# A decoder layer with its norms behind another tile's matmuls, and attention with queries on partitions beside both neighbouring feed-forwards

**Profile.** The page is one execution under the profiler, slowest core; times in us unless marked ns, Lnnn a source line. Parts: engine busy times, 40 slices in busy tenths (PEclk is TensorE's granted clock), DMA queues, the critical chain, the costliest instruction groups (busy, mean ns, idle before and its releaser), DMA issues.

```text
span 2057.6 us, 27492 instructions; the slowest of 8 cores (2055.2 to 2057.6 us)
## 1 busy us (share of the span) xinstructions
PE 1817.2 (88%) x8752; PEld 837.6 (41%) x8752; DVE 881.7 (43%) x1578; ACT 610.2 (30%) x1008; POOL 230.3 (11%) x478
## 2 busy tenths in 40 slices
PE   5989897998989997999988888979999868889796
PEld 2435443443435443443435343434444433334342
DVE  1244636224254525224244675441523557754415
ACT  1114323213133442313123344241221424442412
POOL 1101110111101111111101000111111100001010
PEclk9989998999999998999989999989999889999898
DMA  9978685999969557799977323959999552138592
GB/s 179 166 124 129 107 130 85 152 169 171 183 104 157 90 92 113 120 175 163 190 131 127 69 40 55 147 80 172 153 198 174 94 93 37 32 57 148 82 173 74
DMA packets 70953, 253.88 MB, mean 123 GB/s; under 512 B 7200, under 2 KB 11296, under 8 KB 70816
## 3 DMA queue, kind: packets, MB, share of 16 engines
q0 software_dynamic: 61760, 234.91, 70.3%
q1 hardware_dynamic: 9056, 17.22, 2.9%
HBM read 478.59 MB, written 8.39 MB: 237 GB/s over the span
## 4 chain that ended last, share of the span: by engine, by line
PE 79%; DVE 9%; issue 6%; ACT 4%; DMA 1%; DVEq 0%; ACTq 0%; POOL 0%; POOLq 0%
PE pb L282 63%; PE pb L301 5%; PE pb L385 3%; PE pb L476 2%; PE pb L452 2%; PE pb L478 2%; ACT PT L601 1%; DVE planes L737 1%; DVE xf L655 1%; DVE PT L794 1%; DVE acc L662 1%; PE pb L413 1%; DMA ring<-wpk 1%; PE pb L345 1%; ACT L556 1%
## 5 line engine op out<-in xcount | busy, mean ns | idle before, releaser
L282 PE MATMUL pb<-xb,ring 128*128 128x512 bf16 x4224 | 947.3, 382 | 38.8 <-DMA ring<-wpk 22.9
L282 PEld LDWEIGHTS pb<-xb,ring 128*128 128x128 bf16 x4224 | 413.7, 98 | 546.7 <-issue 67.3
L282 PE MATMUL pb<-hT,ring 128*128 128x512 bf16 x2176 | 476.8, 379 | 15.7 <-DVE hT L701 8.1
L861 POOL DMA_DIRECT2D ring<-wpk x400 | 211.7, 530 | 1455.7 <-PE pb L282 1118.8
L282 PEld LDWEIGHTS pb<-hT,ring 128*128 128x128 bf16 x2176 | 212.1, 98 | 275.3 <-issue 21.3
L701 DVE TENSOR_TENSOR hT<-scr,pb 128x512 bf16<-128x512 f32 x176 | 119.1, 687 | 468.6 <-PE pb L282 424.7
L601 ACT ACTIVATE PT<-pb 128x512 bf16<-128x512 f32 (+1 forms) x320 | 167.3, 533 | 261.4 <-PE pb L452 245.7
L578 ACT ACTIVATE scr<-pb 128x512 f32<-128x512 f32 x176 | 103.1, 598 | 410.4 <-PE pb L282 410.3
L301 PE MATMUL pb<-xb,ring 128*128 128x512 bf16 x384 | 101.7, 434 | 60.8 <-ACT xb L562 60.8
L655 DVE SCALAR_TENSOR_TENSOR xf<-pb,xf 128x512 f32<-128x512 f32 x96 | 66.2, 690 | 197.9 <-PE pb L282 197.9
L551 ACT ACTIVATE scr<-xf 128x512 f32<-128x512 f32 x84 | 53.1, 632 | 272.4 <-DVE xf L655 272.4
(11 more groups left out here) (66 smaller groups left out, 964.0 us busy)
## 6 DMA issues: line engine op xcount, KB each, us to landing
ring<-wpk POOLq DMA_DIRECT2D x304, 512.0 KB, 9.3
ring<-wpk POOLq DMA_DIRECT2D x64, 704.0 KB, 13.3
ring<-wpk POOLq DMA_DIRECT2D x32, 768.0 KB, 15.7
xf<-xT SPq DMA_DIRECT2D x4, 2048.0 KB, 34.1
outT<-xf SPq DMA_DIRECT2D x32, 256.0 KB, 9.6
xb<-xT POOLq DMA_DIRECT2D x4, 1024.0 KB, 18.9
cstf<-cst SPq DMA_DIRECT2D x1, 384.0 KB, 5.2
vecs<-vec SPq DMA_DIRECT2D x1, 48.0 KB, 1.9
```

Of the source, the lines that this page charges most:

```text
L282: ins = e.matmul(pbk[b][:, :], lhsT=ring[slot][:, k * stride + col0:k * stride + col0 + 128], rhs=rhs(k), start=(k == 0), stop=(k == nk - 1))
L861: e.dma_start(out=ring[slot][:, 0:SCH_F[p]], in_=src).then_inc(*landed("slot%d" % slot, gi))
```

**Timings so far.**

- median of 3 runs: 2060.88 us (2060.53 to 2063.43)
- profiled execution, slowest core: span 2057.6 us (cores 2055.2 to 2057.6)
- TensorE, matmul: 1817.2 us busy, 88%, x8752
- VectorE: 881.7 us busy, 43%
- ScalarE: 610.2 us busy, 30%
- weight DMA queue: 234.91 MB, its packets 70.3% of 16 engines' span
- mean granted TensorE clock: 0.956 to 0.959 of full speed

**Computes.**

```python
x = layer_norm(ALPHA * x + 0.5 * swiglu(x, ffn1_w_up[l], ffn1_w_down[l]), ln1_g[l], ln1_b[l])
mix = hybrid_mixer(x, ...)
x = layer_norm(ALPHA * x + mix, ln2_g[l], ln2_b[l])
x = layer_norm(ALPHA * x + 0.5 * swiglu(x, ffn2_w_up[l], ffn2_w_down[l]), ln3_g[l], ln3_b[l])

def hybrid_mixer(x, ...):
    q, k, v, h, g_b, g_c, gates = jnp.split(x @ w_in, SPLITS, axis=-1)
    y_attn = moba_attention(heads(q), heads(k), heads(v)) @ w_proj_attn
    y_conv = (g_b * short_conv(g_c * h, conv_w, conv_b)) @ w_proj_conv
    gate_attn, gate_conv = jnp.split(jax.nn.sigmoid(gates + b_gate), 2, axis=-1)
    return (gate_attn * y_attn + gate_conv * y_conv) @ w_out
```

**Change tried.**

- The program is one list (PLAN) that all engines walk. Its entries are groups of matmuls (U and D of the feed-forwards, K, Q, V, C for the convolution, GA and PP for gates and projections, W for the output), the steps of a row of attention, and the steps of a norm: sums (LM), shift (LR), and one LX for each of 8 chunks.
- The order is changed: beside attention of tile t stand feed-forward 2 of tile t-1 and feed-forward 1 of tile t+1, and each norm's steps stand between matmul groups of another tile or stage, all but the very last norm. xb is double, and xf is written to DRAM after the first norm and read again before the second.
- Attention has 128 queries on partitions. A row is one head and 128 queries: scores in pieces of 512 keys with the triangular mask added by a matmul, the row maximum on VectorE, the exponential on ScalarE with its sum, scaling by 1/sum on VectorE, turns of 128 x 128 on TensorE, copies of them by VectorE (the first eight) and ScalarE, and a product with V of 256 columns for two rows. The chosen blocks enter as a bias per block of 256 keys. There are no planes and no matmuls against ones for the denominator.
- Six of eight silu passes become tanh on ScalarE and one more operation on VectorE; the gates' sigmoid becomes tanh as well. Two operations of the convolution move from VectorE to ScalarE.
- Weights are packed into 110 equal panels of 16 blocks, the ring has seven slots, and the first xb comes in four pieces, from the queue of the weights.

All engines' code is rewritten. The core of it, with lines left out:

```diff
+def tanh_form(t, w):
+    return (t, w) not in ((0, 1), (3, 2))
...
+def row_pieces(t, s):
+    n = 128 * row_chunks(t, s)
+    return [(k, min(512, n - k)) for k in range(0, n, 512)]
...
+def turns_of(t, s):
+    n = row_chunks(t, s)
+    return [range(c, min(c + 8, n)) for c in range(0, n, 8)]
...
+def with_norm(units, t, li, at, step):
+    pieces = {at: [("LM", t, li)], at + 1: [("LR", t, li)]}
+    for c in range(8):
+        pieces.setdefault(at + 2 + c * step, []).append(("LX", t, li, c))
+    out = []
+    for i, x in enumerate(units):
+        out += pieces.pop(i, []) + [x]
+    for i in sorted(pieces):
+        out += pieces[i]
...
+def mixed(convs, ups):
+    out = []
+    convs, ups = list(convs), list(ups)
+    step = max(1, len(ups) // max(1, len(convs)))
+    while convs or ups:
+        out += convs[:1] + ups[:step]
+        convs, ups = convs[1:], ups[step:]
+    return out
...
+def fill_of(t):
...
+    if t == 0:
+        return mixed(convs, ups(1, 1, 8)) + downs(1, 1)
+    if t == 3:
+        return mixed(convs, ups(2, 2)) + downs(2, 2, 0, 8 - HELD)
+    out = mixed(convs[:12], ups(t - 1, 2)) + downs(t - 1, 2)
+    return out + with_norm(mixed(convs[12:], ups(t + 1, 1)), t - 1, 2, 2, 2) + downs(t + 1, 1)
...
+def stage_rows(t):
...
+    def turned(p, half):
+        return [("T",) + p + (half,), (("TD",) if half == 0 else ("TA",)) + p]
+    def product(p):
+        return [("PV", t, p[1], p[2] // 2), ("AO", t, p[1], p[2] // 2)] if p[2] % 2 == 1 else []
...
+    pending = []
+    for r, (h, s) in enumerate(rows):
+        mine = []
+        while fill and (done < total * (r + 1) / len(rows) or fill[0][0][0] == "L"):
+            done += weight.pop(0)
+            mine.append(fill.pop(0))
+        row = (t, h, s)
+        two = len(row_pieces(t, s)) > 2
+        k = max(1, (len(mine) + 1) // 3)
+        A, B, C = mine[:k], mine[k:2 * k], mine[2 * k:]
+        out += [("S",) + row + (0,), ("S",) + row + (1,), ("RM",) + row + (0,)]
+        if p:
+            out += [("SC",) + p]
+        out += [("RM",) + row + (1,)]
+        out += A + pending + [("EX",) + row + (0,)]
+        pending = []
+        if p:
+            out += turned(p, 0)
+        out += B + [("EX",) + row + (1,)]
+        if p and len(turns_of(t, p[2])) > 1:
+            out += turned(p, 1)
+        out += C
+        if p:
+            pending = product(p)
+        p = row
+    last = [[("SC",) + p] + pending, turned(p, 0), turned(p, 1) if len(turns_of(t, p[2])) > 1 else [], product(p)]
+    return out + fill, last
+def plan():
...
+    out = stage_ffn(0, 1)
+    out += with_norm([("U", 1, 1, j, u) for j in range(8) for u in range(2)], 0, 0, 3, 1)
+    for t in range(NT):
+        kqv = [("K", t, h) for h in range(NH)] + [("Q", t, h) for h in range(NH)]
+        kqv += [("V", t, i, sp) for i in range(4) for sp in range(2)]
+        if t >= 2:
+            kqv.append(("GS", t))
+        if t > 0:
+            kqv = with_norm(kqv, t - 1, 1, 3, 2)
+        out += kqv
+        rows, last = stage_rows(t)
+        out += [("X", t)] + rows + [("X", None)]
+        gp = [(k, t, c, u) for (k, c, u) in GP_ORDER]
+        tail = []
+        for x in last:
+            tail += x + [gp.pop(0)]
+        if t < 3:
+            gp = with_norm(gp, t + 1, 0, 0, 2)
+        out += tail + gp
+        out += [("W", t, n) for n in range(8)]
+    out += with_norm([("D", 2, 2, n) for n in range(8 - HELD, 8)], 3, 1, 1, 0)
+    out += with_norm([x for x in stage_ffn(3, 2)], 2, 2, 4, 2)
+    out += [("LM", 3, 2), ("LR", 3, 2)] + [("LX", 3, 2, c) for c in range(8)]
+    return out
+PLAN = plan()
...
+        xf = sb("xf", [128, 8 * T], F32)
+        xb = [sb("xb%d" % i, [128, 8, T], BF16) for i in range(2)]
+        hF = sb("hF", [128, NJ, T], BF16)
...
+            def up(t, w, j, u):
...
+                    freed = ("hid", t, w, j)
+                else:
+                    freed = ("gh", t, w, j) if tanh_form(t, w) else ("silu", t, w, j)
+                b, before = any_bank(unit, freed)
...
+            def scores(t, h, s, half):
...
+                q = qa[:, h, s * 128:(s + 1) * 128]
+                for p in score_halves(t, s)[half]:
...
+                    if p < len(pieces) - 1:
+                        e.matmul(pbk[b][:, 0:n], lhsT=q, rhs=kt(h)[:, k0:k0 + n], start=True, stop=True).then_inc(*sig("mm", *key))
+                    else:
+                        e.matmul(pbk[b][:, 0:n], lhsT=q, rhs=kt(h)[:, k0:k0 + n], start=True, stop=False, skip_group_check=True)
+                        e.matmul(pbk[b][:, n - 128:n], lhsT=identb[:], rhs=trineg[:], start=False, stop=True,
+                                 skip_group_check=True).then_inc(*sig("mm", *key))
...
+            def turn(t, h, s, half):
...
+                for i, c in enumerate(chunks):
+                    ins = e.transpose(pturn[:, i * 128:(i + 1) * 128], p[:, c * 128:(c + 1) * 128], identb[:])
...
+            def weighted(t, h, j):
...
+                    if len(turns_of(t, s)) > 1:
+                        e.wait_ge(*at("ta", t, h, s))
+                n = row_chunks(t, 2 * j + 1)
+                for c in range(n):
+                    q0 = 128 if c == n - 1 else 0
+                    ins = e.matmul(pbk[b][:, q0:256], lhsT=VV[:, c, h * 128:(h + 1) * 128], rhs=PT[:, c, q0:256],
+                                   start=(c == 0), stop=(c == n - 1), skip_group_check=True)
+                ins.then_inc(*sig("mm", *key))
...
+            def exps(t, h, s, half):
...
+                    c0 = k0 % 512
+                    b = negm[r % 2][:, 0:1] if t < 2 else bias[r % 2][:, blk:blk + 1]
+                    e.activation(out=P[r % 2][:, k0:k0 + n], in_=pbk[bank_of["S", t, h, s, p]][:, c0:c0 + n], func=AF.Exp,
+                                 bias=b, scale=1.0, accum_out=den[r % 2][:, i:i + 1]).then_inc(*sig("expp", t, h, s, i))
...
+            def up(t, w, j, u):
+                i = j % 3
+                if u == 0:
+                    if tanh_form(t, w):
+                        e.wait_ge(*at("silu", t, w, j))
+                        e.scalar_tensor_tensor(out=tb[i][:], in0=tb[i][:], scalar=1.0, in1=pbk[bank_of["U", t, w, j, 0]][:, :],
+                                               op0=ALU.add, op1=ALU.mult).then_inc(*sig("gh", t, w, j))
...
+            def row_max(t, h, s, half):
...
+                    b0, full = k0 // 256, w // 256
+                    if full:
+                        e.tensor_reduce(out=bm[i][:, b0:b0 + full], in_=pb[:, 0:full * 256].rearrange("p (a b) -> p a b", b=256),
+                                        axis=AX.X, op=ALU.max).then_inc(*sig("bmax", t, h, s, b0 + full - 1))
+                    if w % 256:
+                        e.tensor_reduce(out=bm[i][:, b0 + full:b0 + full + 1], in_=pb[:, full * 256:w],
+                                        axis=AX.X, op=ALU.max).then_inc(*sig("bmax", t, h, s, b0 + full))
...
+                sel = blkb[:, s * 8 + h, 0:nb]
+                e.wait_ge(*at("bmax", t, h, s, nb - 1))
+                e.tensor_tensor(out=bmk[i][:, 0:nb], in0=bm[i][:, 0:nb], in1=sel, op=ALU.add).then_inc(*sig("negm", t, h, s, 0))
+                e.wait_ge(*at("negm", t, h, s, 0))
+                e.tensor_reduce(out=negm[i][:, 0:1], in_=bmk[i][:, 0:nb], axis=AX.X, op=ALU.max,
+                                negate=True).then_inc(*sig("negm", t, h, s, 1))
+                e.wait_ge(*at("negm", t, h, s, 1))
+                e.tensor_scalar(out=bias[i][:, 0:nb], in0=sel, scalar1=negm[i][:, 0:1], scalar2=None,
...
+            def row_scale(t, h, s):
...
+                e.reciprocal(out=dsum[i][:, 1:2], in_=total).then_inc(*sig("psc", t, h, s, "rec"))
+                e.wait_ge(*at("psc", t, h, s, "rec"))
+                w = 128 * row_chunks(t, s)
+                e.tensor_scalar(out=P[i][:, 0:w], in0=P[i][:, 0:w], scalar1=dsum[i][:, 1:2], scalar2=None,
+                                op0=ALU.mult).then_inc(*sig("psc", t, h, s))
...
+            def turn(t, h, s):
+                n = len(turns_of(t, s)[0])
+                e.wait_ge(*at("mm", "T", t, h, s, 0))
+                e.tensor_copy(out=PT[:, 0:n, (s % 2) * 128:(s % 2) * 128 + 128],
+                              in_=pturn[:, 0:n * 128].rearrange("p (c q) -> p c q", q=128)).then_inc(*sig("td", t, h, s))
...
+            def spill_out(t):
+                    e.wait_ge(*at("xfn", t, 0, c))
+                    e.dma_start(out=spill[t][c], in_=norm_row(t, c)).then_inc(*landed("spw%d" % c, t))
+
+            def spill_in(t, after):
+                for c in range(8):
+                    e.wait_ge(*at("spw%d" % c, after))
+                    e.dma_start(out=xfc(t, 1, c), in_=spill[t][c]).then_inc(*landed("rl%d" % c, t))
+
```

More of the change, by code:

```diff
@@ new lines, in stage_rows @@
+def stage_rows(t):
+    rows = rows_of(t)
+    fill = fill_of(t)
+    weight = [22 if u[0] == "D" else 0 if u[0][0] == "L" else 8 for u in fill]
+    total = sum(weight)
+    done = 0
+    out = []
+    def turned(p, half):
```

(199 more changed lines are left out.)

1181 lines of the change are left out of this document (526 added, 655 removed).

**Predicted.** The prediction took TensorE as the bound, busy 1817.2 of 2057.6 us. Its terms summed as 2061 - 90 - 10 - 87 - 46 + 26 + 12 + 65 = 1931; it forecast 1930 us, between 1870 and 1995.

**After the run.** The edit saved 1.0% of the run time.

The changed kernel took 2041.66 us (median of 5 runs, 2039.22 in the fastest) beside 2060.53 us of the kernel before on the same chip: ratio 0.990, 95% interval 0.9888 to 0.9911. It is faster by 1%, where 1930 us, and at most 1995 us, had been forecast.

The account below looks back on a forecast made before the run.

Parts of the forecast that it names:

- Norms hidden, 90 us: Waits at norms, 96 us of TensorE idle time: norms run beside another tile's matmuls, so 90 us go.
- The end stayed open, as forecast: Last norm of the kernel: it stays open, 27 us with TensorE busy for 8.
- Start, 10 us: Kernel start, 22.9 us idle before the first weights land: 10 us go.
- Planes gone, and turns and mask for the pass against ones: Attention: planes' wait (48 us) and work (39) go; turns replace the pass against ones, +26; triangular mask adds 12.
- the plane piece: Selection-plane matmul 128 columns wide, 39.2 / 384 = 102 ns; cited as the price behind 85 us for 1088 turns.
- The mask's 12 us: Attention scores: the triangular mask adds 128 matmuls of 128 columns on TensorE, +12 us.
- 46 us given back by the clock: 7040 weight matmuls: with fewer pauses they run at 217.5 ns, clock 1.00, not 224 ns; 46 us less.
- Stalls in attention, +65 us: Four attentions: in-order queues with two or three free banks will not hide all the VectorE work; +65 us.
- the strongest other way: Attention: chain from maximum to copy stays open 2 us in 128 rounds, 256 us not 65; about 2120, slower (0.06).

**Why the prediction was wrong.**

The direction was right; the time, 2041.7 us, lies above the range of 1870 to 1995 and 111 us above the sum. Main cause: the change did take most of the norms' and all of the planes' waits off TensorE, and most of that came back, as waits in attention (122.2 us of idle time, where 94 had been forecast), as a reading back from DRAM (38 us, with it left out), and as a clock that stayed where it was (46 us forecast, nothing gained). With four pieces of that work left out together (the reading back, the row maximum and the exponentials in 256s of the last two tiles, the second VectorE operation for hidden blocks) the kernel took 1902.6 us.

- **Norms hidden, 90 us: nearly right.** The waits of 60.8 and 35.5 us before matmuls behind a norm are down to 14.7 for xb and 2.2 for the last tile's sums; 79 us went. The 30.3 us before the other norm sums are not the norm's but those of the reading back: they are gone from the waits when it is left out. The end stayed open, as forecast (24.2 us with TensorE busy 3.1).
- **Start, 10 us: failed.** The first matmul began 10 us earlier (12.7 us against 22.9), but the first feed-forward's 528 matmuls ended at 140.3 us against 140.2 (138.0 to 140.5 against 139.9 to 141.3 over the cores with whole records). In between TensorE waited 15.0 us in all for the pieces of xb and 3.8 us for weights, and was busy 120.3 us with these matmuls in place of 116.2. The DMA engines were busy all through this stretch in both kernels, at 176 and 164 GB/s; that the weights' arrival sets its end is likely from this and was not tested.
- **Planes gone, and turns and mask for the pass against ones: right in total.** TensorE's busy time was to be 1817.2 - 39.2 - 46 + 26 + 12 = 1770 us. It was 1816.0, with 101.6 us of it at 1.2 GHz; taking half of that off gives an estimate of 1765 us at the full clock. With the four pieces out it was 1768.3 us on the same 9520 matmuls, with 36.5 us still at 1.2 GHz, so that this number meets 1770 is in part luck. Turns took 94.0 us where 85 had been assumed; the plane piece that had been named as their price gives 1088 x 102 ns = 111, so the 85 did not follow from it. The mask's 12 us cannot be read by themselves, as its matmuls overlap others. TensorE took 223 us in the last attention with the four pieces out, where 225 had been estimated.
- **46 us given back by the clock: the largest step that failed.** The sum took weight matmuls at clock 1.00 and at the same time 65 us of new stalls. In the changed kernel the granted clock was 0.961 to 0.965, before 0.956 to 0.959; 158 us of the span were granted 1.2 GHz, before 170 (slowest core of each), and TensorE worked 101.6 us of them, before 90.5. So 46 us is about all that the low clock had cost before (an estimate: half of 90.5), and none of it came back. The clock was 0.94 in the last attention, where TensorE stopped often and never longer than 3.4 us. With the four pieces out it was 0.982 to 0.984 with 67 us at 1.2 GHz, and busy time fell by 48 us; of these about 33 are the clock's, by the time worked at 1.2 GHz ((101.6 - 36.5) / 2), and where the rest comes from stays open. The gain was real and hung on the stalls. The Trainium skill, "TensorE: Matmul & The Clock Gate", section "A second HAM failure mode: psum-queue depth-cycling", tells of a clock that swings from short pauses between groups of matmuls; this trace agrees, with 0.94 at those pauses.
- **The reading back of xf: a term that was missing.** One xf buffer for two tiles means that the norm's output goes to DRAM and comes back. The write of the last chunk took 13 us and the reading back 32, behind which TensorE stood idle, 12 to 15 us in the windows around it, in each of three tiles. Without the reading the kernel took 2003.4 us: 38 us. The rows shared the DMA engines with the weights and landed 4.2 us apart; with the norm's steps set closer together they were ready earlier and landed no earlier (2038.6 us).
- **Stalls in attention, +65 us: right in kind, too small.** Besides the planes' 47.7 us there were 28.7 us of idle time in the four attentions before, so 94 were forecast; 122.2 were found, 58.3 of them in the last. That is about 1 us for each of the 128 rows; the strongest other way, with 2 us open in each, was too large. The stalls come from both helpers: without the row maximum (172 us of VectorE work) the kernel took 1988.8 us, without the second operation for hidden blocks (90.5 us, and a bank that comes free earlier) 1988.9 and 1992.6 in the two runs whose cores were all granted nearly the same clock (2000.2 in the median of four), with exponentials of 512 keys, so less ScalarE work alone, 2023.8. VectorE's work itself had been put too high, 240 us in the last attention and 285 in the third, and was busy 201.7 of 309.5 and 238.5 of 379: what counts is not its load but that the next step of TensorE or ScalarE stands behind each operation, in one order for all engines. The Trainium skill, "VectorE: DVE Perf Modes", section "The perf-mode tier table", has tensor_reduce in the slowest mode, 1x, wherever its operand lies; the trace, where its operand lies in PSUM, agrees: 683 ns for 512 columns and 416 for 256, so 267 ns for 256 more, where the scaling of P takes 268 ns for 1024 more (754 ns for 2048 columns, 486 for 1024).
- **The sum of it:** in the profiled cores TensorE's busy time is 46 us above the forecast (1816.0 against 1770) and its idle time 64 us (221.2 against 157), together 110 for a miss of 111 us. The 64 are 30 of reading back, 28 of further stalls, 11 of norms and 6 of the start, less about 11 in other places. The 38 us measured without the reading back hold some busy time too (1808.6 us in place of 1816.0), so they are not to be added to the 46. The last attention alone went from 298.7 us to 244.7 with the four pieces out (medians over the cores).

Open: how much of the waits in attention a second bank for the turns or a looser order of rows would take; neither was tried. The first read waits in SyncE's list until all eight writes are issued (its own write had landed at 409.3 us, it was issued at 426.2); reading each row back right behind its own write was not tried. Nor was the kernel tried with the norms put back in front of their matmuls, so the 79 us are read from the waits alone.

**What to carry to other kernels.**

Work moved beside other work is only hidden as far as each engine's next step is ready in the common order: price the added VectorE and ScalarE operations at a part of their time (here 0.3 to 0.55 us for each us), also where the engine is idle a third of the stage. Do not count a clock gain together with new stalls; take it only if the short pauses go too. Read an earlier start by when its stage ends and not by when it begins. And look in the diff for a buffer that two tiles now share: its trip to DRAM and back is a wait of its own.

**What the runs showed of the hardware.**

- Pauses of at most 3.4 us in the last attention went with a granted clock of 0.94; the same matmuls with fewer pauses ran at 0.99 and 223.2 us busy in place of 241.7 (windows from first to last matmul of the stage; 251.2 in the longer window above).
- Rows of 256 KB took up to 33 us from DRAM, 30 us in the median from issue to landing, while the DMA engines moved 174 to 187 GB/s in all; eight writes and eight reads landed about 4.2 us apart. In the last tile the eight were read late in its attention with little beside them: 3.7 us each in the median, and landings 0.8 us apart. The page's DMA issues (KB each, us to landing):

```profile
xf<-spill SPq DMA_DIRECT2D x24, 256.0 KB, 30.0
KT<-spill SPq DMA_DIRECT2D x8, 256.0 KB, 3.7
```
